# Router logits in column tiles, job gates in one pass, and moved low parts in a conv, attention and mixture-of-experts trunk

## What was changed

The router's weights now lie in tiles of 32 columns, of which 16 are zero. They are the stationary operand and the tokens the moving one, and four column groups hold four partial sums over the 1024 channels. ScalarE copies these to `logT`, and a second matmul with stacked identities sums and transposes them. Fillers go from 36 to 4 and 24. Both high parts of the tokens are made after the scores, both low parts after the picks, and ScalarE's first weight split after the counts. The job gates are split into a high and a low part side by side, gathered in one fp32r pass, and put together by VectorE in place of ScalarE. GpSimd sets up the stacked identities and zeros. The attention arena grows by 64 bytes per partition, and so what lies behind it moves; the persistent tiles grow by 640 bytes, and so the expert area moves.

```diff
-ATT_ARENA = 13680
+ATT_ARENA = 13696
+LGROUP = 32
-        self.rw = sb("rw", [P, KC, EXPERTS])
+        self.rw = sb("rw", [P, KC, LGROUP])
+        self.stack = sb("stack", [P, LGROUP])
+        self.g4h = sb("g4h", [P, TC, 2, EPG + 1], F32R)
+        self.logT = sb("logT", [P, SEQ])
@@ GpSimd, start of the kernel
-            pool.wait_ge(s_pool, 3)
+            chain(g.memset(M.rw[:], 0.0))
+            chain(g.memset(M.stack[:, 0:EXPERTS], 0.0))
+            for j in range(P // LGROUP):
+                ps = slice(LGROUP * j, LGROUP * j + EXPERTS)
+                chain(g.tensor_copy(M.stack[ps, 0:EXPERTS], M.ident[ps, ps]))
@@ job gates
-            mm = pe.matmul(M.ps[:, SPARE, j * (EPG + 1):(j + 1) * (EPG + 1)],
-                           M.pick[:, c, j * P:(j + 1) * P].bitcast(F32), M.g4r[:, c], start=(c == 0),
-                           stop=(c == TC - 1))
+            mm = pe.matmul(M.ps[:, SPARE, 2 * j * (EPG + 1):2 * (j + 1) * (EPG + 1)], M.pick[:, c, j * P:(j + 1) * P],
+                           M.g4h[:, c].rearrange("p x e -> p (x e)"), start=(c == 0), stop=(c == TC - 1))
-def act_job_gates(nc, act, M, X):
+def dve_job_gates(nc, dve, M, X):
+    dve.wait_ge(X.s.jg, 1)
+    both_parts = M.ps[:, SPARE, 0:2 * X.jobs * (EPG + 1)].rearrange("p (j x e) -> p j x e", j=X.jobs, x=2)
+    nc.vector.tensor_copy(M.jgate[:, 0:X.jobs], both_parts[:, :, 0]).then_inc(X.s.jge, 1)
+    dve.wait_ge(X.s.jge, 1)
+    nc.vector.tensor_tensor(M.jgate[:, 0:X.jobs], M.jgate[:, 0:X.jobs], both_parts[:, :, 1], ALU.add
+                            ).then_inc(X.s.jge, 1)
+    dve.wait_ge(X.s.jge, 2)
@@ router, TensorE
-            for k in range(KC):
...
-                for c in range(TC):
-                    mm = pe.matmul(M.ps[:, LOGITS + c, 0:EXPERTS], M.hT[:, k, c * P:(c + 1) * P], M.rw[:, k],
-                                   start=(k == 0), stop=(k == KC - 1))
...
-            keep_clock(pe, M, SPARE, 36)
+            for i in range(KC):
+                k = 4 * (i % 2) + i // 2
+                pe.wait_ge(s_hTa if k < 4 else s_hTd, i // 2 + 1)
+                j = i % 4
+                mm = pe.matmul(M.ps[LGROUP * j:LGROUP * (j + 1), LOGITS, 0:SEQ], M.rw[:, k], M.hT[:, k],
+                               start=(i < 4), stop=(i >= 4))
+            mm.then_inc(s_parts, 1)
+            keep_clock(pe, M, SPARE, 4)
+            for c in range(TC):
+                pe.wait_ge(s_logT, c + 1)
+                pe.matmul(M.ps[:, LOGITS + 1, c * 64:c * 64 + EXPERTS], M.logT[:, c * P:(c + 1) * P], M.stack[:, 0:EXPERTS],
+                          start=True, stop=True).then_inc(s_logits, 1)
+            keep_clock(pe, M, SPARE, 24)
@@ router, ScalarE
-            a.copy(M.hpart[0][:, 0], M.h[:, 0]).then_inc(s.h_hi, 1)
+            act.wait_ge(s_parts, 1)
             for c in range(TC):
-                act.wait_ge(s_logits, c + 1)
-                a.activation(score[:, c], M.ps[:, LOGITS + c, 0:EXPERTS], ACT.Sigmoid, scale=M.stat[:, 6 + c:7 + c]
-                             ).then_inc(s_score, 1)
-            a.copy(M.hpart[0][:, 1], M.h[:, 1]).then_inc(s.h_hi, 1)
-            st.split_hi(act, base + PRE_HI)
+                a.copy(M.logT[:, c * P:(c + 1) * P], M.ps[:, LOGITS, c * P:(c + 1) * P]).then_inc(s_logT, 1)
+            act.wait_ge(s_logits, TC)
+            for c in range(TC):
+                a.activation(score[:, c], M.ps[:, LOGITS + 1, c * 64:c * 64 + EXPERTS], ACT.Sigmoid,
+                             scale=M.stat[:, 6 + c:7 + c]).then_inc(s_score, 1)
+            for c in range(TC):
+                a.copy(M.hpart[0][:, c], M.h[:, c]).then_inc(s.h_hi, 1)
...
             a.copy(M.counts[:], M.ps[:, LOGITS, 64:68]).then_inc(s_counts, 1)
+            st.split_hi(act, base + PRE_HI)
@@ router, VectorE
-            dve.wait_ge(s.h_hi, 1)
-            v.tensor_tensor(M.hpart[1][:, 0], M.h[:, 0], M.hpart[0][:, 0], ALU.subtract).then_inc(s.h_lo, 1)
...
-            dve.wait_ge(s.h_hi, 2)
-            v.tensor_tensor(M.hpart[1][:, 1], M.h[:, 1], M.hpart[0][:, 1], ALU.subtract).then_inc(s.h_lo, 1)
+            for c in range(TC):
+                dve.wait_ge(s.h_hi, c + 1)
+                v.tensor_tensor(M.hpart[1][:, c], M.h[:, c], M.hpart[0][:, c], ALU.subtract).then_inc(s.h_lo, 1)
...
-            dve.sem_inc(s.gates, 1)
+            ln(v.tensor_copy(M.g4h[:, :, 0], M.g4r[:]))
+            v.tensor_tensor(M.g4h[:, :, 1], M.g4r[:], M.g4h[:, :, 0].bitcast(F32), ALU.subtract).then_inc(s.gates, 1)
...
-            dve.wait_ge(s.jge, 1)
+            dve_job_gates(nc, dve, M, X)
             dve_experts(nc, dve, M, X)
```

More of the change, by code:

```diff
@@ L375, in _ @@
                 st.load(sp, i)
-            sp.dma_start(M.rw[:], T["router_w"].rearrange("(k p) e -> p k e", p=P)).then_inc(s_small, 16)
+            sp.wait_ge(s_pool, 4)
+            sp.dma_start(M.rw[:, :, 0:EXPERTS], T["router_w"].rearrange("(k p) e -> p k e", p=P)).then_inc(s_small, 16)
             sp.dma_start(M.rb[:], T["router_bias"].partition_broadcast(P)).then_inc(s_small, 16)
@@ L831, in pe_job_gates @@
         for c in range(TC):
-            mm = pe.matmul(M.ps[:, SPARE, j * (EPG + 1):(j + 1) * (EPG + 1)],
-                           M.pick[:, c, j * P:(j + 1) * P].bitcast(F32), M.g4r[:, c], start=(c == 0),
-                           stop=(c == TC - 1))
+            mm = pe.matmul(M.ps[:, SPARE, 2 * j * (EPG + 1):2 * (j + 1) * (EPG + 1)], M.pick[:, c, j * P:(j + 1) * P],
+                           M.g4h[:, c].rearrange("p x e -> p (x e)"), start=(c == 0), stop=(c == TC - 1))
     mm.then_inc(s.jg, 1)
-def act_job_gates(nc, act, M, X):
[L839 to L843, removed]
+def dve_job_gates(nc, dve, M, X):
[6 more added lines that the diff above has]
+    dve.wait_ge(X.s.jge, 2)
 def pe_turn_picks(pe, M, X, half):
     s = X.s
-    pe.wait_ge(s.jge, 1)
+    pe.wait_ge(s.jge, 2)
     if half:
@@ L961, in act_experts @@
             if e == 0:
-                act_job_gates(nc, act, M, X)
+                act.wait_ge(s.jge, 2)
             st.wait_used(act, X.base + i)
@@ L1024, in moe_phase @@
     s = X.s
-    s_sumsq, s_var, s_std, s_rstd, s_turned, s_hTa, s_hTd, s_logits, s_score, s_ch, s_gm, s_rank, s_counts, s_ovf = (
+    s_sumsq, s_var, s_std, s_rstd, s_turned, s_hTa, s_hTd, s_logits, s_score, s_ch, s_gm, s_rank, s_counts, s_ovf, s_parts, s_logT = (
         sem(f"{t}_{k}") for k in ("sumsq", "meansq", "std", "rstd", "h_turned", "hT_act", "hT_dve", "logits", "scores",
-                                  "chain", "groups", "ranks", "counts", "overflow"))
+                                  "chain", "groups", "ranks", "counts", "overflow", "logit_parts", "logT"))
     LOGITS, RANKS = 4, 6
@@ L1118, in _ @@
             keep_clock(pe, M, SPARE, 16)
-            for k in range(KC):
[L1120 to L1123, removed]
-                for c in range(TC):
-                    mm = pe.matmul(M.ps[:, LOGITS + c, 0:EXPERTS], M.hT[:, k, c * P:(c + 1) * P], M.rw[:, k],
-                                   start=(k == 0), stop=(k == KC - 1))
-                    if k == KC - 1:
-                        mm.then_inc(s_logits, 1)
-            keep_clock(pe, M, SPARE, 36)
+            for i in range(KC):
[11 more added lines that the diff above has]
+            keep_clock(pe, M, SPARE, 24)
             pe.wait_ge(s_gm, 1)
@@ L1290, in body @@
                     dve_take_gather(nc, dve, M, O, k)
-                dve.wait_ge(O.s.jge, 1)
+                dve_job_gates(nc, dve, M, O)
                 dve_experts(nc, dve, M, O)
```

## What the kernel has to compute

```python
def moe_ffn(h, router_w, router_bias, w1, w3, w2):      # D_MODEL 1024, 16 experts in 4 groups
    hf = h.reshape(-1, d)                               # 256 tokens; h is already rmsnormed
    scores = jax.nn.sigmoid((hf @ router_w).astype(jnp.float32))
    biased = scores + router_bias.astype(jnp.float32)
    grp = biased.reshape(-1, N_EXPERT_GROUPS, EXPERTS_PER_GROUP)
    grp_score = lax.top_k(grp, TOP_K)[0].sum(-1)
    g_sel = jnp.argmax(grp_score, axis=-1)
    in_grp = (jnp.arange(N_EXPERTS) // EXPERTS_PER_GROUP)[None, :] == g_sel[:, None]
    _, top_idx = lax.top_k(jnp.where(in_grp, biased, -jnp.inf), TOP_K)
    top_w = jnp.take_along_axis(scores, top_idx, axis=-1)
    top_w = top_w / top_w.sum(-1, keepdims=True)
    gate = (jax.nn.one_hot(top_idx, N_EXPERTS) * top_w[..., None]).sum(1)
    out = jnp.zeros_like(hf)
    for e in range(N_EXPERTS):                          # D_EXPERT 512
        y = (jax.nn.silu(hf @ w1[e]) * (hf @ w3[e])) @ w2[e]
        out = out + gate[:, e:e + 1] * y
```

## Where the time went without the edit

| | |
|---|---|
| time before, median of 3 runs | 927.54 us (926.49 to 928.05) |
| profiled execution | 928.1 us |
| its span | 926.2 us |
| granted TensorE clock, mean | 0.973 |
| PE busy | 880.2 us (95%) |
| PEld busy | 738.1 us (80%) |
| DVE busy | 733.8 us (79%) |
| ACT busy | 574.2 us (62%) |
| POOL busy | 10.8 us (1%) |
| HBM read | 232.25 MB, 252 GB/s over the span |

### Profiler output for the unedited kernel

How to read it: one execution, slowest core, us unless ns; L and a number is a source line. 1 busy time by engine, 2 the same in 40 slices (tenths; PEclk the granted TensorE clock), 3 DMA queues, 4 the chain that set the end, 5 groups by cost and what they waited for, 6 DMA issues and landing times. The chain is left out here.

```text
span 926.2 us, 12289 instructions
## 1 busy us (share of the span) xinstructions
PE 880.2 (95%) x4944; PEld 738.1 (80%) x4944; DVE 733.8 (79%) x783; ACT 574.2 (62%) x551; POOL 10.8 (1%) x30
## 2 busy tenths in 40 slices
PE   5999799999999999998999899899999999999997
PEld 5987678888888888886888688678888888888885
DVE  3688757888988988985865757757888988988984
ACT  4342446777777777773735734356777777777771
POOL 3000000000000000000000000000000000000000
PEclk7998899999999999999899899999999999999999
DMA  6956131899999999995574200041999999999961
GB/s 226 314 174 206 48 135 48 294 367 380 364 374 380 360 372 372 351 396 211 172 238 181 92 2 1 28 156 46 338 366 365 383 381 374 364 379 373 363 261 48
DMA packets 110064, 238.13 MB, mean 257 GB/s; under 512 B 7530, under 2 KB 19340, under 8 KB 110002
## 3 DMA queue, kind: packets, MB, share of 16 engines
q1 hardware_dynamic: 107968, 235.64, 70.6%
q10 hardware_dynamic: 2034, 1.63, 0.7%
HBM read 232.25 MB, written 1.05 MB: 252 GB/s over the span
## 5 line engine op out<-in xcount | busy, mean ns | idle before, releaser
L214 DVE TENSOR_TENSOR lo<-raw,hi 128x2048 fp32r<-128x2048 f32 x218 | 498.9, 2290 | 93.5 <-ACT hi L208 90.3
L208 ACT CAST hi<-raw 128x2048 fp32r<-128x2048 f32 x218 | 417.2, 1914 | 171.3 <-PE ps L161 160.5
L159 PE MATMUL ps<-hi,moe_xg_hi 128*128 128x512 f32 x512 | 203.1, 397 | 1.8 <-PE ps L161 1.8
L161 PE MATMUL ps<-hi,moe_xg_lo 128*128 128x512 f32 x512 | 199.7, 390 | 0.0
L160 PE MATMUL ps<-lo,moe_xg_hi 128*128 128x512 f32 x512 | 199.5, 390 | 0.0
L159 PEld LDWEIGHTS ps<-hi,moe_xg_hi 128*128 128x128 f32 x512 | 96.1, 188 | 23.5 <-DVE moe_gu L998 4.2
L161 PEld LDWEIGHTS ps<-hi,moe_xg_lo 128*128 128x128 f32 x512 | 96.2, 188 | 20.6
L160 PEld LDWEIGHTS ps<-lo,moe_xg_hi 128*128 128x128 f32 x512 | 96.3, 188 | 18.9
L159 PE MATMUL ps<-hi,moe_gut_hi 128*128 128x512 f32 x256 | 99.6, 389 | 0.0
L160 PE MATMUL ps<-lo,moe_gut_hi 128*128 128x512 f32 x256 | 99.6, 389 | 0.0
L161 PE MATMUL ps<-hi,moe_gut_lo 128*128 128x512 f32 x256 | 99.6, 389 | 0.0
(11 more groups left out here) (318 smaller groups left out, 1065.6 us busy)
## 6 DMA issues: line engine op xcount, KB each, us to landing
raw<-in_moe_w SPq DMA_DIRECT2D x192, 1024.0 KB, 6.3
raw<-in_a_w_in SPq DMA_DIRECT2D x8, 1024.0 KB, 9.0
raw<-in_w_kv SPq DMA_DIRECT2D x6, 1024.0 KB, 7.3
raw<-in_a_w_out SPq DMA_DIRECT2D x4, 1024.0 KB, 7.0
raw<-in_b_w_in SPq DMA_DIRECT2D x4, 1024.0 KB, 5.2
raw<-in_b_w_out SPq DMA_DIRECT2D x4, 1024.0 KB, 5.3
conv_arena<-conv_arena ACTq DMA_DIRECT2D x40, 35.5 KB, 2.8
h<-in_x SPq DMA_DIRECT2D x2, 512.0 KB, 7.0
```

The costliest lines, as they stand in the source:

```text
L159: pe.matmul(out, x[0], w[0], start=start, stop=False)
L161: return pe.matmul(out, x[1], w[0], start=False, stop=stop)
L208: self.nc.scalar.copy(self.M.hi[:, n % PARTS], self.M.raw[:, n % RAWS]).then_inc(self.hi, self.counted(n))
L214: eng.tensor_tensor(self.M.lo[:, x], self.M.raw[:, n % RAWS], self.M.hi[:, x], ALU.subtract).then_inc(self.lo, self.counted(n))
```

## Expected

TensorE was taken to bound the kernel, busy 95% of the span. Gains of 0.85 us (gather) and 0.4 us (job gates), 1.25 us per layer, plus 0.2 us in layer 1, made 2.7 us: 924.9 us, range 923.4 to 926.7.

## Timing with the edit

The edit cost 1.1% of the run time.

The changed kernel takes 937.98 us (median of 4 runs, 936.15 to 938.72) where the kernel before took 927.06 us beside it. The ratio is 1.0114, with a 95% interval of 1.0096 to 1.0132: slower by 1.1%. The profiled execution's span is 936.4 us.

The account below looks back on a forecast made before the run.

Parts of the forecast that it names:

- In the expert streams every microsecond by which TensorE starts earlier is kept: Expert streams: TensorE, busy 95% of the span, bounds the kernel, so each microsecond of earlier start is saved in full.
- Nothing is added for the moved attention inputs, as no row shows that their place costs time: Attention: moving its inputs to other addresses was given no gain or loss.
- Logits and gather: Start of each expert layer: scores end 0.5 us sooner, picks replace counts as the limit, gather starts about 0.85 us earlier.
- Job gates: Gate pass: 8 records for 16, about 0.95 us for 1.84, less about 0.5 us of TensorE waiting; 0.4 us kept.
- The sum of the router: Both expert layers' starts: 1.25 us per layer, plus 0.2 us in layer 1 from fewer fillers; together 2.7 us.
- The strongest way to the other side: Gathers' first half: new TensorE idle gaps, each about 1 us, bring clock 0.50; up to 4 us, about 929.5 us.

## Afterwards

### Why the prediction was wrong

The forecast was 924.9 us, faster by 2.7 us; the kernel became 10.9 us slower. The main cause of the loss is where the tiles lie. The router's new tiles push the expert area 640 bytes on. Its tokens (stationary) and the weight parts (moving) then no longer lie at the same place modulo 256 bytes but 128 apart, and each step of 512 columns takes 232 ns where it took 227 ns. With that shift alone, and the router as it was, the kernel took 939.8 us against 927.6 us. With the whole change and 128 more bytes behind the persistent tiles, so that the places agree again, it took 923.3 us.

- **In the expert streams every microsecond by which TensorE starts earlier is kept.** This step failed in what it took for granted: that the streams themselves stay as they are. The forecast summed the starts of the two expert phases only. A 100 us window of a stream held 449 matmuls before and 438 after, at the same granted clock of 1.00. From the first product behind the gates to the last scatter matmul that is 279.8 us for 274.1 us, 11.4 us for both layers, four times the forecast gain.
- **Nothing is added for the moved attention inputs, as no row shows that their place costs time.** This was the one term on places. It was put at nothing, and it left out the 640 bytes that move the expert area. The set of addresses was there to compare, and so was a hint of the price, in the trace of the kernel before: its expert products had steps of 227 ns, and the attention's inputs, at 64 modulo 256, beside weight parts at 128, had median steps of 226 to 232 ns, by product. In the changed kernel the attention's inputs are at 0, with the weight parts at 128, and have about 232 ns; with both at 128 they have 227 ns. A multiple of 128 bytes is thus not enough: what matters is to be equal to the other operand modulo 256.
- **Logits and gather: 0.85 us earlier.** The mechanism was right and the size a little low. The forecast was that column tiles shorten the logits, and that the gather then waits for the picks and not for the counts (the number of tokens in each group). 16 records took 1.11 us as forecast, the scores ended 0.7 us earlier in the phase (forecast 0.5), and the gather started 1.05 us earlier. As forecast, the picks held it: in layer 0 they ended at 148.89 us, 0.1 us ahead of it, and the counts at 148.40 us. In layer 1 the gather started 1.27 us earlier in the phase, 0.2 us more than in layer 0, as forecast; the clock stayed at 1.00 while the fillers ran.
- **Job gates: 0.4 us.** The term was too small, by the wait in it. From the pass's start to the next product it was 0.87 us for 1.70 us, close to the forecast 0.9 us less, but of the 0.5 us that TensorE was to wait for the gates nothing came: the pass started 0.23 us after the product before it, which is that product's own step. (With the places in agreement it was 0.34 to 0.35 us, so 0.1 us of waiting.) From the gather's start to the product behind the gates 0.7 us were won.
- **The sum of the router.** With the tiles' places in agreement the stretch from the transposes to the product behind the gates took 23.8 us in both layers, against 25.6 and 25.8 us: 3.7 us against a forecast of 2.7 us. That is from one execution, whose span was 8.3 us shorter than the one profiled before. Of the rest, 3.7 us lie in the attention, where the faster steps are worth about 0.6 us and the granted clock was 0.98 for 0.95, and 1.1 us in the convolution. The medians differ by 4.3 us; how much of that is the router was not told apart. With the expert area at the changed kernel's place the old router took 939.78 us and the new one 937.98, 1.8 us less; these two also differ by 64 bytes in where the attention's inputs lie.
- **The strongest way to the other side, about 929.5 us.** This way was that new idle gaps of TensorE bring the low clock into the gathers, for up to 4 us; its numbers give 928.9 us and not 929.5. The mechanism is real and its price was too high. In layer 1 the level of 0.50, that is 1.2 GHz, fell on the first half of the gather after two stretches in which TensorE was busy 5% and 26% of a microsecond, and that half took 5.50 us for 3.91 us: 1.6 us, beside a loss of 10.9 us. With the changed kernel moved as a whole by 128 bytes it came in both layers, 5.46 us each; with the places in agreement in neither (3.89 us in layer 1). So the low clock met three of the six gathers that were profiled with the new router, and none of the six with the old one. The gaps alone don't bring it: in the changed kernel itself layer 0 had the same two stretches and a clock of 1.00.

The Trainium skill, TensorE: Matmul & The Clock Gate, "Step-by-step: what each phase is for", says that TensorE reads the moving operand and the next weights through two ports, and that "Loading the next tile's weights doesn't steal SBUF read bandwidth from the running matmul." Taken to mean that a step doesn't depend on where the two operands lie, this differs from the runs here: a step gets 5 ns longer when only their relative place changes, and the measurement decides. The runs don't show what in the chip is shared.

### What to carry to other kernels

When a change adds or resizes a tile, list the addresses of all later tiles before and after, and compare them modulo 256 for the pairs that meet in long runs of matmuls. In a kernel bound by TensorE, count matmuls in an equal window of the steady stream in both traces before looking at the place that was edited. An unused tile of 128 bytes took the changed kernel from 937.98 to 923.26 us here, while the rewrite of the router was worth 3.7 us over its two stretches where the clock stayed up, and 0.6 us in the kernel where it fell in both gathers.

### What the runs showed of the hardware

- An fp32r matmul of 512 columns with its own weight load takes a step of 227 ns when stationary and moving operand start at the same place modulo 256 bytes (128 and 128, or 0 and 0), and 232 ns when they differ by 128 (128 and 0, or 0 and 128), at a granted clock of 1.00. A difference of 64 cost too: the attention's inputs had median steps of 226 to 232 ns at 64 beside weight parts at 128, and 231 to 236 ns at 192 beside 128 (the kernel before with its later areas 640 bytes on). Distances that are multiples of 256 but not of 512 are fast too: in the kernel with 128 bytes behind the persistent tiles the tokens' high part starts 67328 bytes, 131.5 times 512, behind the weights' high part, and the step is 227 ns.
- Neither the other engines' splits of the weights into high and low parts nor the DMA loads explain it. In the steps of the expert products during which neither ScalarE nor VectorE was splitting weights, the mean was 226.7 ns (76 steps) before and 233.2 ns (77 steps) after; in those of them during which no DMA packet was in flight either, it was 226.7 ns (53 steps) and 233.5 ns (56 steps).
- With 256 columns the effect was absent: the convolution's input products have a median step of 120 ns where the places agree modulo 256 and 119 ns where they don't.
- Eight fp32 matmuls of 256 columns in four column groups (16 records) took 1.11 us, against 3.70 us for the 32 records of 16 columns that they replace.
